# Two transformer blocks on one core: the passage from the experts to the feed-forward rebuilt

### What does this kernel compute?

```python
# end of the first block
x_new = x_new + gt2 * hier_moe(hx2, w_group, w_router, w_gate, w_up, w_down)   # expert: (silu(x@g) * (x@u)) @ d
x = rms_norm(x_new, final_g)                  # y = x * rsqrt(mean(x*x) + EPS) * g

# beginning of the second block
c_act = jax.nn.silu(c)
ada = c_act @ w_ada[l] + b_ada[l]             # 9 * 1024 columns: sh1, sc1, g1, ...
h = modulate(rmsnorm(x, ffn1_norm[l]), sh1, sc1)
x = x + FFN_RES_WEIGHT * g1[:, None, :] * swiglu(h, ffn1_w_in[l], ffn1_w_out[l])
```

### What was edited?

The last pair of experts is taken out of the loop on every engine: no gather behind it, no weights for a next expert, and its last down weights come in two halves with a semaphore each. The register with the largest load is read before this pair. `combine` of the last expert closes its own accumulation, in two parts, and the residual starts after the first. The two norms take their sums from one pass over the squares with two columns on the right side (`square_sums`), and the first norm's gain on `xT` is applied later, inside the feed-forward. The four modulation items are loaded as row pieces before the experts' first weights, and multiplied during the routing in the place of matmuls with zeros.

```diff
 # SyncE
+            wait_item_read(sp, readers[3])
+            load_ada_piece(0)
             sp.wait_ge(sem("mg_ready"), KD)
+            for i in range(1, 4):
+                load_ada_piece(i)
+            for s in (4, 5):
+                wait_item_read(sp, readers[s])
+            load_gate(1, 1)
+            sp.wait_ge(sem("pieces_read"), N_PIECES + 1)
+            load_down(0, 0)
+            sp.wait_ge(sem("pieces_read"), N_PIECES + 3)
             load_up(1, 1)
+            sp.wait_ge(sem("pieces_read"), N_PIECES + 4)
             load_down(1, 1)
-            for s in (3, 4):
-                wait_item_read(sp, readers[s])
-            load_down(0, 0)
-            wait_item_read(sp, readers[5])
-            load_gate(1, 1)
...
-            for i in range(4):
-                if i == 3:
-                    sp.wait_ge(sem("experts_done"), 1)
-                load("ada", f"ada{i}", chunked(w_ada, 512 * i, 512 * i + 512), f"row_ada{i}")
 # TensorE
+            def ada_piece(i):
+                pe.wait_ge(sem(f"ada_piece_full{i}"), 16)
+                w = ring((3, 6, 7, 8)[i]).rearrange("p (k n) -> p k n", k=2)
+                for k in range(2):
+                    for m in range(4):
+                        last = pe.matmul(bank[1][32 * m:32 * m + 32, :], lhsT=cond_ada[:, 2 * i + k, :],
+                                         rhs=w[:, k, 512 * m:512 * m + 512], start=(i == 0 and k == 0), stop=(i == 3 and k == 1),
+                                         skip_group_check=True)
+                last.then_inc(sem("pieces_read"), 1)
             token_norm("n2", squares, 3)
-            keep_busy(4)
+            ada_piece(0)
+            keep_busy(1)
...
-            keep_busy(14)
+            for i in range(1, 4):
+                ada_piece(i)
             b = open_job("positions")
...
             gather_pair(1)
             turn_weights(1)
-            with pe.Fori(0, N_EXPERTS // 2) as it:
+            pe.wait_ge(sem("rows_copied"), 3)
+            for m in range(4):
+                last = pe.matmul(bank[5][:, 8 * m:8 * m + 8], lhsT=mod_acc[:, 0, m * P:(m + 1) * P],
+                                 rhs=block_select[:, :, :].rearrange("p i s -> p (i s)"), start=(m == 0), stop=True,
+                                 skip_group_check=True)
+            last.then_inc(sem("ada_turned"), 1)
+            pe.wait_ge(sem("job_emptied"), done_jobs[0])
+            for i in range(4):
+                pe.matmul(bank[i][:, :], lhsT=zeros[:, 0:P], rhs=zeros[:, :], start=True, stop=False, skip_group_check=True)
+            pe.wait_ge(sem("ada_taken"), 1)
+            with pe.Fori(0, N_EXPERTS // 2 - 1) as it:
                 for u in range(2):
                     expert(u, it * 2 + u + 1, it + 2, it * 16 + 16, it * 2 + u + 2)
             pe.wait_ge(sem("busiest_ready"), 1)
             most = pe.value_load(busiest[0:1, 0:1], min_val=0, max_val=T)
+            expert(0, N_EXPERTS - 1, N_EXPERTS // 2 + 1, 8 * N_EXPERTS, N_EXPERTS)
+            expert(1, N_EXPERTS, None, 8 * N_EXPERTS, None, "last_down_full")
...
             pe.wait_ge(sem("y_ready"), N_EXPERTS + 1)
-            combine(1, range(4))
-            for i in range(4):
-                last = pe.matmul(bank[i][:, :], lhsT=zeros[:, 0:P], rhs=zeros[:, :], start=False, stop=True, skip_group_check=True)
-            last.then_inc(sem("experts_done"), 1)
-            pe.wait_ge(sem("y_moe_read"), 4)
-            token_norm("fin1", squares)
-            row_job("ada", "row_ada0", "ada0", cond_ada)
-            for i in range(1, 4):
-                row_job("ada", f"row_ada{i}", f"ada{i}", cond_ada)
-                turn_row_job(f"col_ada{i - 1}", (i - 1) % 2, f"row_ada{i - 1}")
-            turn_row_job("col_ada3", 1, "row_ada3")
+            for part in range(2):
+                last = combine(1, (2 * part, 2 * part + 1), stop=True)
+                last.then_inc(sem("experts_done"), 1)
+            for i, pair in enumerate(PAIRS_BY_COMBINE):
+                pe.wait_ge(sem("ffn1_squares"), i + 1)
+                for k in (2 * pair, 2 * pair + 1):
+                    for tb in range(2):
+                        last = pe.matmul(bank[6][:, 2 * tb:2 * tb + 2], lhsT=squares[:, k, tb * P:(tb + 1) * P],
+                                         rhs=square_sums[:, k, :], start=(k == 0 and tb == 0), stop=(k == KD - 1),
+                                         skip_group_check=True)
+            last.then_inc(sem("norm_summed"), 1)
+            spread_factor("ffn1", bank[7], 0)
+            spread_factor("fin1", bank[6], 2)
...
-            token_norm("ffn1", squares)
             feed_forward("ffn1", True)
 # ScalarE, in front of the feed-forward
+            act.wait_ge(sem("down_done"), N_EXPERTS)
             ff_round("ffn1", 2, 0, 32)
+            norm_squares("ffn1", xT, squares, "y_moe_read", 1, 1, PAIRS_BY_COMBINE)
 # VectorE, inside the feed-forward
+                if key == "ffn1":
+                    dve.wait_ge(sem("fin1_factor"), 1)
+                    norm_gain("fin1", "final_g", col_a, rstd[:, 0:T])
```

More of the change, by code:

```diff
@@ L72 @@
 JOB = {name: j for j, name in enumerate(JOBS)}
-NORM = {name: j + 1 for j, name in enumerate(["n2", "fin1", "ffn1", "mix", "ffn2", "last"])}
+SUMMED = {name: j + 1 for j, name in enumerate(["n2", "ffn1", "mix", "ffn2", "last"])}
+NORM = {name: j + 1 for j, name in enumerate(["n2", "ffn1", "fin1", "mix", "ffn2", "last"])}
 assert len(JOB) == len(JOBS)
@@ L80 @@
 N_MOD_PIECES = 4
+N_PIECES = N_MOD_PIECES + 8
 PRE = ([(f"mod{i}", i + 1) for i in range(N_MOD_PIECES)]
@@ L100, in ring_places @@
     place, loads = {}, [0] * RING
-    for part, items in (("pre", PRE), ("ada", [(f"ada{i}", f"row_ada{i}") for i in range(4)]), ("mid", MID)):
+    for part, items in (("pre", PRE), ("mid", MID)):
         for at, (name, _) in enumerate(items):
@@ L105, in ring_places @@
                 s = 5
-            if part == "ada" and at >= 2:
-                s = at + 1
             if part == "mid":
@@ L151, in mixed_blocks_kernel @@
         token_rstd = sb("token_rstd", [P, 2, 4])
+        square_sums = sb("square_sums", [P, KD, 2])
+        eps_squared = sb("eps_squared", [P, 1])
         head_rstd = sb("head_rstd", [P, 2, 2 * 16])
@@ L286, in job_wide @@
             return job_bank(name)[:, :].rearrange("p (a t) -> p a t", a=2)
+        PAIRS_BY_COMBINE = (0, 2, 1, 3)
         SET = {"n1": 0, "c1": 1, "n2": 0, "ffn1": 1, "mix": 2, "ffn2": 0}
@@ L420, in _, with load_ada_piece @@
                     load_piece(name, 1 + int(name[4:]) // 4, int(name[4:]) % 4, reader)
+            w_ada = ins["w_ada_2"][0]
+            ADA_SLOTS = (3, 6, 7, 8)
+            def load_ada_piece(i):
+                dst = ring(ADA_SLOTS[i]).rearrange("p (k n) -> p k n", k=2)
+                sp.dma_start(dst, w_ada[2 * P * i:2 * P * i + 2 * P, 0:2048].rearrange("(k p) n -> p k n", p=P))\
+                  .then_inc(sem(f"ada_piece_full{i}"), 16)
             w_gate, w_up, w_down = ins["w_gate"][0], ins["w_up"][0], ins["w_down"][0]
@@ L454, in _ @@
             load_w_out("w_out1", "merge3")
+            wait_item_read(sp, readers[3])
+            load_ada_piece(0)
             sp.wait_ge(sem("mg_ready"), KD)
+            for i in range(1, 4):
[6 more added lines that the diff above has]
+            sp.wait_ge(sem("pieces_read"), N_PIECES + 3)
             load_up(1, 1)
+            sp.wait_ge(sem("pieces_read"), N_PIECES + 4)
             load_down(1, 1)
-            for s in (3, 4):
-                wait_item_read(sp, readers[s])
-            load_down(0, 0)
-            wait_item_read(sp, readers[5])
-            load_gate(1, 1)
             readers.clear()
-            with sp.Fori(1, N_EXPERTS // 2) as it:
+            with sp.Fori(1, N_EXPERTS // 2 - 1) as it:
                 for u in range(2):
                     load_expert(u, it * 2 + u, it * 2 + u - 1)
+            load_expert(0, N_EXPERTS - 2, N_EXPERTS - 3)
+            sp.wait_ge(sem("gate_done"), N_EXPERTS - 2)
+            load_gate(1, N_EXPERTS - 1)
+            sp.wait_ge(sem("gate_up_done"), N_EXPERTS - 2)
+            load_up(1, N_EXPERTS - 1)
+            sp.wait_ge(sem("down_done"), N_EXPERTS - 2)
+            down = expert_w(1)[2].rearrange("p (h c) n -> p h c n", h=2)
+            for h, arrived in ((0, "down_full1"), (1, "last_down_full")):
+                rows = w_down[N_EXPERTS - 1][h * HALF_E:(h + 1) * HALF_E, :]
+                sp.dma_start(down[:, h], rows.rearrange("(p c) n -> p c n", p=P)).then_inc(sem(arrived), 16)
             sp.wait_ge(sem("busiest_ready"), 1)
@@ L515, in feed_forward @@
                 load_ff_in(2, w_in_ff, 0, key)
-                wait_item_read(sp, readers[3])
+                if 3 in readers:
+                    wait_item_read(sp, readers[3])
                 load_ff_out(3, w_out_ff, 0, key)
                 for s in (0, 1):
-                    wait_item_read(sp, readers[s])
+                    if s in readers:
+                        wait_item_read(sp, readers[s])
```

(142 more changed lines are left out.)

16 lines of the change are left out of this document (3 added, 13 removed).

### What does the profiler show before the change?

The page is one execution under the profiler, slowest core; times in us unless marked ns, Lnnn a source line. Parts: engine busy times, 40 slices in busy tenths (PEclk is TensorE's granted clock), DMA queues, the critical chain, the costliest instruction groups (busy, mean ns, idle before and its releaser), DMA issues.

```text
span 1599.3 us, 21944 instructions
## 1 busy us (share of the span) xinstructions
PE 1522.8 (95%) x9256; PEld 1044.8 (65%) x9256; DVE 566.0 (35%) x1014; ACT 384.0 (24%) x623; POOL 28.2 (2%) x38
## 2 busy tenths in 40 slices
PE   4999999999999999999999799999999999999997
PEld 2875864444444444344444378989887767899997
DVE  4256231111111110001111148788745363265555
ACT  2214031111111101111111135444400041254443
POOL 1002000000000000000000000000100000000000
PEclk9999979999999999999999969999999999899998
DMA  9839729999999999999999977788595231345550
GB/s 364 323 122 372 279 107 424 431 433 426 431 430 426 430 432 427 432 426 429 433 427 430 360 242 261 268 295 295 203 361 191 73 139 43 115 138 193 196 184 26
DMA packets 112825, 480.33 MB, mean 300 GB/s; under 512 B 3820, under 2 KB 51161, under 8 KB 93329
## 3 DMA queue, kind: packets, MB, share of 16 engines
q1 hardware_dynamic: 111680, 476.99, 75.7%
q0 software_dynamic: 688, 1.79, 0.3%
q10 hardware_dynamic: 417, 0.99, 0.2%
HBM read 478.68 MB, written 1.06 MB: 300 GB/s over the span
## 4 chain that ended last, share of the span: by engine, by line
PE 70%; DMA 23%; DVE 4%; ACT 1%; issue 1%; SPq 0%; DVEq 0%; ACTq 0%
DMA arena<-in_w_up_dram 21%; PE psum L927 17%; PE psum L1248 12%; PE psum L1328 8%; PE psum L1354 7%; PE psum L1333 5%; PE psum L1267 5%; PE psum L1232 2%; DMA arena<-in_w_mod_dram 2%; PE psum L1214 2%; PE psum L948 2%; DVE mod_acc L1977 1%; PE psum L1075 1%; PE psum L1125 1%; PE psum L1140 1%
## 5 line engine op out<-in xcount | busy, mean ns | idle before, releaser
L1248 PE MATMUL psum<-arena,squares 128*64 128x384 f32 x2048 | 341.4, 491 | 19.7 <-DMA arena<-in_w_up_dram 14.1
L1248 PEld LDWEIGHTS psum<-arena,squares 128*64 128x64 f32 x2048 | 146.9, 138 | 216.2 <-issue 183.0
L1869 DVE TENSOR_TENSOR mixT<-mixT,psum 128x384 f32<-128x384 f32 x32 | 26.5, 828 | 494.1 <-PE psum L1248 494.1
L927 PE MATMUL psum<-hT,arena 128*128 128x256 f32 (+1 forms) x784 | 173.6, 383 | 2.8 <-DVE hT L2100 1.5
L1267 PE MATMUL psum<-arena,small 128*64 128x512 f32 x768 | 171.9, 596 | 0.0
L927 PEld LDWEIGHTS psum<-hT,arena 128*128 128x128 f32 (+1 forms) x784 | 149.6, 191 | 26.1 <-issue 3.3
L1328 PE MATMUL psum<-ff_x_parts,ff_w_hi 128*128 128x512 f32 x672 | 160.6, 391 | 0.0
L1328 PEld LDWEIGHTS psum<-ff_x_parts,ff_w_hi 128*128 128x128 f32 x672 | 123.2, 188 | 24.4
L1267 PEld LDWEIGHTS psum<-arena,small 128*64 128x64 f32 x768 | 52.3, 137 | 96.0 <-issue 94.1
L1913 DVE TENSOR_TENSOR ff_w_lo<-arena,ff_w_hi 128x2048 fp32r<-128x2048 f32 x44 | 100.6, 2286 | 2.6 <-ACT ff_w_hi L825 2.5
L1333 PEld LDWEIGHTS psum<-ff_x_parts,ff_w_lo 128*128 128x128 f32 x704 | 90.6, 192 | 3.3
(11 more groups left out here) (299 smaller groups left out, 1570.4 us busy)
## 6 DMA issues: line engine op xcount, KB each, us to landing
arena<-in_w_gate_dram SPq DMA_DIRECT2D x32, 3072.0 KB, 33.3
arena<-in_w_up_dram SPq DMA_DIRECT2D x32, 3072.0 KB, 35.6
arena<-in_w_down_dram SPq DMA_DIRECT2D x32, 3072.0 KB, 31.8
arena<-in_ffn_w_in_dram SPq DMA_DIRECT2D x44, 1024.0 KB, 7.5
arena<-in_w_ada_dram SPq DMA_DIRECT2D x18, 2048.0 KB, 12.5
arena<-in_w_mod_dram SPq DMA_DIRECT2D x12, 2048.0 KB, 13.8
arena<-in_w_in_dram SPq DMA_DIRECT2D x11, 2048.0 KB, 19.4
arena<-in_ffn_w_out_dram SPq DMA_DIRECT2D x22, 1024.0 KB, 4.9
```

The source lines that it names most:

```text
L927: last = pe.matmul(dst, lhsT=lhs[i], rhs=rhs[i], start=(i == 0), stop=(i == n - 1))
L1248: last = pe.matmul(b[64 * half:64 * half + 64, 0:HALF_E], lhsT=xeT[:, k, u * SLOTS:(u + 1) * SLOTS], rhs=w[:, k, half * HALF_E:(half + 1) ...
```

### What were the times without the change?

| what | before |
|---|---|
| median of 3 runs | 1595.69 us (1593.29 to 1605.0) |
| the profiled execution, its time | 1601.12 us |
| its span in the trace | 1599.3 us |
| PE / DVE / ACT busy share of the span | 95% / 35% / 24% |
| chain that ended last, by engine | PE 70%, DMA 23%, DVE 4%, ACT 1%, issue 1% |
| DMA, mean over the span | 300 GB/s, 480.33 MB |

### What did the forecast say?

The prediction took the experts to be bound by their weights' arrival and the stretch after them by engines waiting in turn; 30.9 us removed less 3.5 added gave about 27.5 us, so 1568 us, between 1559 and 1579.

### Faster or slower?

Run time went down by 1.5%.

| what | before | after |
|---|---|---|
| median | 1597.52 us (4 runs, 1593.29 to 1605.0) | 1574.01 us (4 runs, 1570.93 to 1577.44) |
| ratio after to before, 95% interval | | 0.985 [0.980, 0.990] |
| profiled execution: time, span | 1601.12, 1599.3 us | 1577.44, 1575.6 us |
| PE / DVE / ACT busy share | 95% / 35% / 24% | 95% / 36% / 24% |
| chain that ended last | PE 70%, DMA 23%, DVE 4%, ACT 1% | PE 68%, DMA 24%, DVE 5%, ACT 1% |

What follows compares the result with a forecast made beforehand.

Steps and rivals of the forecast that it cites:

- a serial stretch: From the last up weights' landing to the first feed-forward matmul: engines wait in turn, and 30.9 us of rows go.
- a second root and spread: Between the experts and the feed-forward: the second norm's own root and spread add about 0.5 us.
- TensorE's wait for the first squares: Ahead of the norm sums: TensorE waits behind ScalarE's rounding of the first feed-forward weights, about 0.5 us added.
- one norm with the items: After the experts: one of two norms goes with the four modulation items, from 919.11 to 940.93 us, 21.82 us.
- the rest 9.1: Around the last pair: gather 3.57 us, zero matmuls 0.98, issue about 1.3 go; the 3.24 us residual hides behind column sums.
- The experts' weights should not end later: In the DMA queue: 8.4 MB of modulation weights fill idle time, so the experts' weights end no later.
- a hole of the DMA queue: Before the experts: the queue moved nothing from 210 to 220 us, nor much around it; the 8.4 MB go there.
- the pieces in the routing: In the routing: modulation pieces replace matmuls with zeros, and their turning stands before the first expert; 1.5 us added.
- the gain on a nearly full VectorE: In the feed-forward: the first norm's gain, about 3.2 us of VectorE, enters a nearly full stage and costs 1 us.
- The way to the other side: Expert 1's up and down miss the hole, weights slide some 20 us, feed-forward weights land 8 us late; about 1596 us.

### Why the prediction came out as it did

**The main cause, which the prediction named.** The kernel became faster because a serial stretch became 30.9 us shorter. Between the landing of the last up weights and the first feed-forward matmul one engine waits for the next, with no work of other data to fill in. That stretch was 58.83 us before the change and is 27.91 after: 30.9 us. The prediction took 30.9 us out of it and put about 1 us back, 0.5 for a second root and spread and 0.5 for TensorE's wait for the first squares; the wait is there with 0.78 us, while from the last sums to the first feed-forward matmul it took 3.03 us, as before (3.04). The runs between the two kernels show that it is a chain, out of which each part takes its own rows, and not a late transfer: with the modulation items alone moved into the routing the stretch took 47.38 us, and the kernel was at 0.993 [0.990, 0.996] of its time; with the last pair of experts also out of the loop it took 36.19 us and 0.987 [0.984, 0.990]; with the two norms in one as well, 27.91 us and 0.985 [0.980, 0.990]. So the items took 11.4 us out of the stretch, the last pair with its combine and residual 11.2, the one pass for both norms 8.3. The last step is shown by the stretch alone, since the two ratios overlap.

**The pieces inside it.** The prediction gave one norm with the items 21.82 us and the rest 9.1. The runs between the two kernels give 19.7 and 11.2: the sum is right, the division off by 2 us. The last pair gave more mostly because the sums behind the combine took 4.04 us in the run with two norms, where they were 7.00 before. The sums keep the same 32 matmuls; what they take goes with the granted clock: 7.00 us at 0.50 before, 5.34 us at a mean of 0.67 in the kernel after, 3.73 us at 1.00 with the gain left out, where nothing ahead of them had changed. The Trainium skill ("TensorE: Matmul & The Clock Gate", section "What's actually happening") says that the clock has two levels, 1.2 and 2.4 GHz, and that how many matmuls fall to the lower one differs between runs of one kernel. The traces agree on the levels: 1.00 in our rows is the 2.4 GHz level, 0.50 the 1.2 GHz one, and 0.67 is a stretch in which the clock changed. The norms gave 2 us less partly for the same reason: in the kernel after, the last up matmuls stood at a clock of 0.76 and took 7.08 us, 1.7 more than with two norms in sequence. Why the clock was lower there stays open. That the forecast of the stretch came out within 1 us is therefore partly luck: the clock moved its rows by 1 to 3 us, some up and some down.

**"The experts' weights should not end later": off by 1.4 us.** The prediction put the 8.4 MB of modulation weights into a hole of the DMA queue, which had moved nothing from 210 to 220 us. What filled it, with 315 GB/s, were experts' weights that the modulation pieces had pushed back: the pieces themselves were asked for from 153 to 173 us and were in by 192 us, after which the queue moved nothing until the second expert's gate weights were asked for at 199.98 us and the first expert's down weights at 209.69. From the issue of the third expert's gate weights to the last up matmuls it took 655.75 us before, and 657.16, 657.25, 657.22 and 657.78 in the four kernels with the pieces in the routing. The hole was filled beyond its end: the second expert's up and down weights, now asked for at 220 to 222 us, were still arriving (425 GB/s from 230 to 235 us, where before the queue moved 3), and the down weights landed at 238.8 us, 1.4 us after the third expert's gate weights were asked for. That this made the 1.4 us fits all four traces and was not tested by itself. The stretch ahead of it, with the pieces' matmuls in it, came to +0.6 us with the whole change but -1.0 with the items alone, so a cost of the pieces' matmuls is not shown. The prediction had 1.5 us for the pieces in the routing, and the traces before and after give 2.1 for the two stretches together.

**The feed-forward, the term that was mis-sized: 1 us forecast, 3.2 measured.** The forecast was for the gain on a nearly full VectorE, and with the gain left out that part is found at 1.1 us. The rest is clock, a term that the prediction did not have: 0.7 us at the first step (9.86 us at a mean of 0.64 instead of 9.17 at 0.70) and 1.5 us in one set of 24 matmuls behind a wait for the modulation products (4.47 us at 0.62 instead of 2.94 at 1.00). That drop is not the gain's: it stayed when the gain was left out (4.47 us), and with two norms in sequence it came at 1044 us, two rounds later (4.46 us). In the traces of the kernel before and of the one with the items alone no such step stands out. The three traces with the last pair out of the loop have one drop each and the two others none; with one trace of each kernel, that the change made it more likely is neither shown nor excluded.

**Not forecast: 1.9 us in stretches that the change does not touch,** 1.4 ahead of the routing and 0.5 behind the first feed-forward. In the first, 16 early matmuls took 3.28 us instead of 1.92, at a granted clock of 0.76 in the window around them instead of 1.00, and the whole 1.4 us is there by 42 us, long before the first load that the change moves (153 us). The forecast's terms come to 30.9 less 3.5, which is 27.4 us. The traces fell 3.7 us short of that: 1.0 more from the chain, 0.6 less in routing and weights, 2.2 less in the feed-forward and 1.9 less where nothing was changed.

**The way to the other side did not come.** It needed the second expert's weights to miss the hole, which would have moved the whole stream by some 20 us, and the feed-forward's to land 8 us late. The stream moved by 1.4 us. The second did not happen at all: ScalarE rounded the first feed-forward weights at 911.66 us straight behind its own table load, so they had landed by then.

### What carries over to other kernels?

Between two stages that are each near their limit, look for the stretch in which one engine waits for the next, measure it from the last landing to the first matmul of the next stage, and take out rows of that chain; busy shares don't show it. Work that depends on nothing there (here 8.4 MB of weights and their matmuls) belongs where queue and TensorE have room earlier, but it's worth only what the next chain behind it allows: 11.4 us here of 13 us of rows. When a gain comes back short by a few us, compare the two traces mark by mark before blaming the change: here some 3.6 us of the 7.2 given back outside the stretch were a lower clock (0.7, 1.5 and 1.4 us), partly where nothing was touched, and another 1.7 us were hidden inside the stretch that won.

### What did the runs show of the hardware that was not expected?

- The same 32 column sums, 128x128 weights against two columns, took 3.73 us at a granted clock of 1.00 and 5.34 at a mean of 0.67; with one column they took 4.04 at 0.91 and 7.00 at 0.50. In these rows the time follows the clock; a cost of the second column doesn't show.
- In the feed-forward TensorE waits for VectorE once a round, 0.8 us. Before the change 24 matmuls behind that wait ran at a granted clock of 1.00 (2.94 us). With the gain left out the wait was 0.8 us too, and the clock behind it 0.62 (4.47 us); ahead of it, it was 1.00 in both. The same wait is followed by a drop or by none.
- While experts' weights stream in, the queue moves 425 to 431 GB/s in the slices of the page after (39 us each), with this one core running. The Trainium skill ("DMA: Bandwidth & Descriptors", section "Where 436 GB/s comes from") gives 435 GB/s as the ceiling of the SBUF ports and about 358 as the share of HBM, half a stack, that binds a core's transfers from HBM; this trace stays under the first and goes beyond the second.
